# Choosing one of eight programs by a linear nest of comparisons in place of a balanced tree

## What was changed

A linear nest.

In the new nest the first comparison is with 7, and its `Else` holds share7; its `If` holds the comparison with 6, whose `Else` holds share6, and so on down to share0. The comparisons stand one behind the other ahead of all programs, and the eight programs keep their order in the streams. So the core of share s makes 8 - s comparisons (share0 seven), and every core but core 0 jumps exactly once, from the failed comparison straight to its own program.

```diff
-    def branch(first, last):
-        if last - first == 1:
-            build(nc, every[first], dram, early)
+    def branch(last):
+        if not last:
+            build(nc, every[0], dram, early)
             return
-        middle = (first + last) // 2
-        with nc.If(share < middle):
-            branch(first, middle)
+        with nc.If(share < last):
+            branch(last - 1)
         with nc.Else():
-            branch(middle, last)
-
-    branch(0, len(every))
+            build(nc, every[last], dram, early)
+
+    branch(len(every) - 1)
```

## The computation

```
def hybrid_layer(x, params, conv_buf, C0, n0, m0, kv_past):
    ...
    a = rms_norm(x, g_mix_pre)
    z = a @ w_in
    ...
    h_m, C, n, m = mlstm_chunkwise(q_m, k_m, v_m.reshape(B, T, H_M, HD_M), ...)
    ...
        h_a = dilated_attention_prompt(q_a, k_a, v_a, slopes)
    ...
    mix = jnp.concatenate([h_m, h_a.astype(x.dtype).reshape(B, T, D_A)], axis=-1) @ w_out
    x = x + rms_norm(mix, g_mix_post)
    hf = rms_norm(x, g_ffn_pre)
    f = (jax.nn.silu(hf @ w_gate) * (hf @ w_up)) @ w_down
    x = x + rms_norm(f, g_ffn_post)
    return x, kv_new, C, n, m, new_conv
```

## Baseline

| what | value |
|---|---|
| time, median of 3 runs | 761.57 us (761.43 to 764.33) |
| the profiled execution's own time | 763.7 us |
| its span, on the slowest core (core 7) | 761.9 us |
| spans of the eight cores | 705.9 to 761.9 us |
| PE busy on core 7 | 668.8 us, 88% of the span |
| DVE, ACT, POOL busy on core 7 | 56%, 39%, 21% |
| read from HBM by core 7 | 82.75 MB |

### Profiler output for the unedited kernel

How to read it: one execution, slowest core, us unless ns; L and a number is a source line. 1 busy time by engine, 2 the same in 40 slices (tenths; PEclk the granted TensorE clock), 3 DMA queues, 4 the chain that set the end, 5 groups by cost and what they waited for, 6 DMA issues and landing times. The chain is left out here.

```text
span 761.9 us, 13978 instructions; the slowest of 8 cores (705.9 to 761.9 us)
## 1 busy us (share of the span) xinstructions
PE 668.8 (88%) x5732; PEld 484.8 (64%) x5732; DVE 430.4 (56%) x850; ACT 294.1 (39%) x540; POOL 156.8 (21%) x197
## 2 busy tenths in 40 slices
PE   0489798999798889999999989999996869999894
PEld 0245464457587755676896556565654759999894
DVE  0587862333536553302424677777884458999762
ACT  0555641322343512201213333443444546667550
POOL 0243631300021200000000211212324353333211
PEclk9999998999757889979999999999995779999997
DMA  5599745200314242000203100202112736888931
GB/s 126 181 293 316 222 131 126 83 1 15 104 45 135 91 128 83 1 1 1 70 2 114 59 29 29 66 11 84 35 60 63 273 104 193 277 272 309 307 140 37
DMA packets 27475, 87.95 MB, mean 115 GB/s; under 512 B 5773, under 2 KB 9174, under 8 KB 27168
## 3 DMA queue, kind: packets, MB, share of 16 engines
q1 hardware_dynamic: 26054, 81.46, 33.4%
q0 software_dynamic: 1328, 5.32, 2.3%
HBM read 82.75 MB, written 4.01 MB: 114 GB/s over the span
## 5 line engine op out<-in xcount | busy, mean ns | idle before, releaser
L238 DVE TENSOR_TENSOR share_f_w_cut<-share_f_w_raw,share_f_w_cut 128x1024 bf16<-128x1024 f32 (+1 forms) x60 | 89.7, 1533 | 14.0 <-ACT share_f_w_cut L230 14.0
L250 PE MATMUL share_m_ps_u<-share_w_cut,share_x_hi 128*128 128x384 bf16 (+7 forms) x304 | 92.4, 304 | 2.9 <-PEq L196 2.7
L252 PE MATMUL share_m_ps_u<-share_w_cut,share_x_lo 128*128 128x384 bf16 (+7 forms) x304 | 92.2, 303 | 0.0
L251 PE MATMUL share_m_ps_u<-share_w_cut,share_x_hi 128*128 128x384 bf16 (+7 forms) x304 | 92.2, 303 | 0.0
L250 PE MATMUL share_f_ps<-share_f_h_in,share_f_w_cut 128*128 128x168 bf16 x352 | 79.0, 241 | 7.0 <-DVE share_f_h_in L2005 3.8
L251 PE MATMUL share_f_ps<-share_f_h_in,share_f_w_cut 128*128 128x168 bf16 x352 | 79.0, 241 | 0.0
L252 PE MATMUL share_f_ps<-share_f_h_in,share_f_w_cut 128*128 128x168 bf16 x352 | 78.9, 241 | 0.0
L250 PE MATMUL share_p_ps_v<-share_w_cut,share_x_hi 128*128 128x394 bf16 (+2 forms) x136 | 46.9, 345 | 36.2 <-DVE share_w_cut L238 29.2
L238 POOL TENSOR_TENSOR share_w_cut<-w_raw,share_w_cut 128x1536 bf16<-128x1536 f32 (+1 forms) x20 | 52.9, 2649 | 119.2 <-ACT share_w_cut L230 119.1
L250 PE MATMUL share_m_ps_u<-share_x_hi,share_w_cut 128*128 128x512 bf16 (+3 forms) x240 | 75.9, 321 | 0.7 <-ACT share_m_o_gate L1175 0.7
L252 PE MATMUL share_m_ps_u<-share_x_hi,share_w_cut 128*128 128x512 bf16 (+3 forms) x240 | 75.8, 321 | 0.0
(11 more groups left out here) (320 smaller groups left out, 1678.8 us busy)
## 6 DMA issues: line engine op xcount, KB each, us to landing
share_f_w_raw<-in_weights SPq DMA_DIRECT2D x44, 512.0 KB, 5.1
share_f_w_raw<-in_weights SPq DMA_DIRECT2D x16, 704.0 KB, 6.3
share_p_x_tok_then_unit<-in_share_x_rows SPq DMA_DIRECT2D x15, 512.0 KB, 6.0
w_raw<-in_weights SPq DMA_DIRECT2D x10, 768.0 KB, 4.5
w_raw<-in_weights SPq DMA_DIRECT2D x14, 512.0 KB, 3.6
share_a_bias_then_probs<-in_share_bias SPq DMA_DIRECT2D x12, 379.0 KB, 3.0
share_p_x_raw<-in_share_x_turned SPq DMA_DIRECT2D x5, 512.0 KB, 6.9
x_first<-in_share_x_turned SPq DMA_DIRECT2D x5, 512.0 KB, 6.2
```

The costliest lines, as they stand in the source:

```text
L238: (engine or self.nc.vector).tensor_tensor(cut[:, 1, half * n:half * n + n], self.raw(p)[0][:, 0:n], cut[:, 0, half * n:half * n + n], ALU ...
L250: pe.matmul(out, w_hi, x_hi, start=first, stop=False, skip_group_check=True)
L251: pe.matmul(out, w_hi, x_lo, start=False, stop=False, skip_group_check=True)
L252: return pe.matmul(out, w_lo, x_hi, start=False, stop=last, skip_group_check=True)
```

## Timing with the edit

Run time went down by 0.9%.

The changed kernel takes 755.39 us, median of 20 runs, the kernel before 762.5 in 20 runs beside it: a ratio of 0.991, 95% interval 0.9888 to 0.9932: a small gain, 0.9%, but clear of the noise. Forecast were 753.6 us and, against the 761.57 of then, a ratio of 0.9895. The profiled execution took 751.73 us for a span of 749.9. (Executions in which the cores of one die ran at a lowered clock are left out of the ratios here and of the medians by core.)

What follows compares the result with a forecast made beforehand. The slowest core was taken to bound the kernel: core 7 at 761.9 less 9.0 gives 752.9, core 4 752.0. Adding 1.8 gives 754.7; against the median, 752.6 to 754.7, middle 753.6 us; range 749.5 to 758.5.

Steps and rivals of the forecast that it cites:

- What bounds the kernel: Slowest core's span: core 7 ends last at 761.9 us, core 4 8.4 us earlier, capping a gain on core 7 alone.
- Two jumps off core 7: Core 7's start: keeping one jump of three saves 9.0 us, bounds 8.3 and 11.8, giving a span of 752.9.
- Core 4: Core 4's start: its one jump now lands on its program, saving 1.5 us (nothing to 3.5), giving 752.0.
- the comparison behind the landing: Core 4's old jump landed on two comparisons; one possible reason for its later start, within nothing to 3.5 us.
- the place of the landing: Where core 4's jump lands; the other possible reason for its later start, within nothing to 3.5 us.
- The first jump's 5.3 to 7.9 us: DVE's later start after one failed comparison: 5.3 us on core 1, 7.9 on core 2, 7.4 on core 4.
- Comparisons: Comparisons ahead of the programs: between nothing and 0.86 us each; taken as nothing for cores 4 and 7.
- The sum: Core 7's 752.9 plus 1.8 around the span, 754.7; against the median 752.6 to 754.7, middle 753.6; chance 0.70.
- The front: Rival, 0.13: early stage, short of transfers, takes back core 7's gain, leaving 4.0 us; 757.6 to 759.7 us.
- Distance: Rival, 0.08: core 7's jump over seven programs costs 2.6 us more, leaving a gain of 6.4; 755.2 to 757.3 us.
- nothing: Rival, 0.05: late starts are not the jumps' doing but go by the core's number; time stays 761.6 us.
- slower: Rival, 0.04: cores 1 to 7 ask for tiles at once, core 4's rate falls from 306 to 219 GB/s; 767.7 us.

Runs made afterwards that it cites:

- the chain: Changed kernel with the nest turned round into a chain of Else parts, so the core of share s jumps s times, core 7 seven times; 783.09 us.
- the two jumps: Changed kernel with an outer comparison with 6 ahead of a nest of share0 to share5: core 7 jumps twice, core 6's jump lands on a comparison; 759.56 us.
- the tree with other shares: Kernel before, its balanced tree untouched, with 32 tokens moved from core 4 to core 3; ratio 1.0085 to the kernel before.

## Review

### Why the prediction came out as it did

*What bounds the kernel.* Core 7 was last and core 4 stood behind it as a cap: that held. Core 4 is now last in two thirds of the executions, and the gain is 6.7 us by the medians of the slowest span (760.0 to 753.3) where core 7 alone gained 9.8.

*Two jumps off core 7.* Predicted 9.0 us, measured 9.8 (8.4 on the one chip). The jumps were the cause, and the 198 matmuls by 60 us that I lent core 7 from core 4 were near: it made 217 in one profile and 200 in the second. The first V result's change of 10.5 shows how little is absorbed behind it. That lateness lasts was read from cores 0 and 1; the chain, in which 31.4 of 36.5 us reached the end, and the two jumps, 7.8 of 6.7, bear it out.

*Core 4.* Predicted 1.5, measured 1.5 over all executions and nothing on the one chip, so the agreement is luck. Nor did the step that I gave hold. I saw two causes, the comparison behind the landing and the place of the landing, and half favoured the first. Its DVE hardly moved (11.34 to 11.10), core 2's not at all (11.79 to 11.95), though both had lost comparisons there. Its SP began 2.9 us sooner, and this recurs: 14.97 us in the tree with other shares, 12.15 in the second profile of the changed kernel. Why SP alone, no run tells; core 4 lost two comparisons behind its landing, and the experiment put back only one, on core 6. Nor is SP's start the jump's alone: core 0, which never jumps, has it at 8.40 us before and 9.30 after. Most of what core 4 won early it had lost again by 60 us.

*The first jump's 5.3 to 7.9 us.* This step failed: I put the difference between cores down to "what follows the landing". One comparison there changes nothing on DVE. A good part of a first jump's size comes from the early transfers: it is 3.0 to 3.7 us without them in flight, 6.4 to 9.1 with them. What makes it differ from core to core stays open. The error cost nothing here, since the change leaves one such jump on either reading.

*Comparisons.* Taken at nothing, measured about 0.07 us; core 0's start at 2.89 is even below the 3.9 to 7.4 that I gave it, because I started from a single profile: the tree's core 0 began at 3.93 in one and 3.18 in another, a spread larger than four comparisons. The Trainium skill, Advanced Engine Details and Errata, section Control Flow Timing, has about 108 ns, of the same size. Its 51 ns for a branch is far from what a jump to another share's program cost here, 3.0 us or more. The Trainium skill, Runtime: NRT & Kernel Launch, section Instruction fetch mechanics, says of such jumps that a taken branch to a target outside the current two pages of instructions makes the engine wait for a DMA fetch. The trace agrees: on core 7 the two instruction queues moved 25 packets for three jumps in the first 24 us, and 10 for one.

*The sum* was 1.3 us too good: 8.0 us forecast (761.57 to 753.6), 6.7 by the medians. Two steps were off. The gap of 8.4 us between cores 7 and 4 came from one execution, in which core 7 was 1.9 above its median and core 4 0.9 below; by the medians it is 5.6. And I set core 7 at 752.9 and core 4 at 752.0 and took the larger; core 4 came out at 752.9 and core 7 at 750.2, and the time is the later of two cores that each vary, 753.3 in the middle. That lies above either median, and I had it only as a choice between two ends.

*The rivals.* The front did not take core 7's gain back (217 matmuls by 60 us), though it did take back core 4's early lead. Distance has no price that shows (9.82 over seven programs), "nothing" and "slower" failed at the first rows (the starts, and 307 GB/s). The middle of the front's two ends is 758.65 and not the 758.5 that closes the range; nothing hangs on it.

### What to carry to other kernels

Count the taken jumps on the path of the core that ends last, not the comparisons: here a comparison that holds costs about 0.07 us, a jump to another program 3 us at best and some 6 more for each further one, and on the slowest core little of it was made good by the end (31.4 of 36.5 us were left). Before valuing a gain on the slowest core, read the next one: a gain of 9.8 us on core 7 became 6.7, as core 4 was 5.6 behind it. And once two cores end together, the time is the later of two that vary, so a change must help both to show.

### What the hardware showed that was not expected

The fetch behind a jump is later when the kernel's transfers are in flight: a first jump takes 3.0 to 3.7 us with none, 4.1 to 6.3 with the gains and the first tile (starts of 7.3 to 9.5, less core 0's 3.18), 7.2 to 8.1 with the first half of the weights as well (10.5 to 11.4, less 3.28), 6.4 to 9.1 with all four (7.2 to 8.3 in the second profile of the changed kernel). Loads that are issued ahead of a branch to save time delay the branch; here core 7's PE still starts 4.7 us earlier with them than without.

A further jump costs 6.2 us where the first costs 3.5, with no transfer of the core in flight for either; over the six further jumps the step from one core's start to the next is 5.0 to 7.5 us.

Core 4's span goes with its mean granted clock: over the 27 executions of the changed kernel its median is 747.6 us where the mean granted clock was 0.944 or more (9 of them), and 755.5 where it was 0.935 or less (8). That spread, 7.9 us, is larger than the effect of the change, so single profiles of the experiments with core 4 at 0.933 (758.0, 761.2) say nothing of their edits. Which is the cause of the other, no run tells.
